# A Mamba time-step projection with the weights stationary in four 32-column parts

**Trace summary.** How to read it: one execution, slowest core, us unless ns; L and a number is a source line. 1 busy time by engine, 2 the same in 40 slices (tenths; PEclk the granted TensorE clock), 3 DMA queues, 4 the chain that set the end, 5 groups by cost and what they waited for, 6 DMA issues and landing times.

```text
span 1425.3 us, 16027 instructions
## 1 busy us (share of the span) xinstructions
PE 1195.7 (84%) x6320; PEld 643.4 (45%) x6321; DVE 311.0 (22%) x623; ACT 201.0 (14%) x385; POOL 115.9 (8%) x129
## 2 busy tenths in 40 slices
PE   2688999999999999999992299999988787787740
PEld 0235666665545455545542244444544444444420
DVE  0101221131122224120018510111111211111128
ACT  2002111012021222100012100110111111111102
POOL 2010000000000002000005100000000000000016
PEclk9778999989999999999996599999999999999975
DMA  9988787747657529652530468877999999999953
GB/s 332 421 339 274 286 343 277 278 163 280 251 206 284 220 71 360 229 188 79 221 118 33 177 252 302 311 278 293 384 407 413 411 414 400 390 412 412 426 205 114
DMA packets 71717, 401.09 MB, mean 281 GB/s; under 512 B 6489, under 2 KB 6713, under 8 KB 39645
## 3 DMA queue, kind: packets, MB, share of 16 engines
q1 hardware_dynamic: 63216, 368.59, 66.1%
q0 software_dynamic: 6944, 23.99, 5.1%
q10 hardware_dynamic: 1520, 7.98, 1.5%
HBM read 394.85 MB, written 17.22 MB: 289 GB/s over the span
## 4 chain that ended last, share of the span: by engine, by line
PE 65%; DMA 26%; DVE 6%; issue 1%; ACT 1%; POOL 0%; SPq 0%; POOLq 0%; DVEq 0%
PE bank L815 20%; DMA arena<-in_w_up_dram 20%; PE bank L892 10%; PE bank L1163 8%; PE bank L819 5%; PE bank L810 5%; DMA arena<-in_w_ada_dram 5%; PE bank L1160 5%; PE bank L1186 4%; PE bank L836 1%; PE bank L1183 1%; PE bank L910 1%; DVE arena L1480 1%; DVE arena L1481 1%; PE bank L1146 1%
## 5 line engine op out<-in xcount | busy, mean ns | idle before, releaser
L815 PE MATMUL bank<-arena 128*128 128x512 f32 x640 | 287.1, 599 | 0.0
L1160 PE MATMUL bank<-arena 128*64 128x256 f32 x1536 | 185.5, 399 | 60.6 <-DMA arena<-in_w_gate_dram 33.2
L815 PEld LDWEIGHTS bank<-arena 128*128 128x128 f32 x640 | 118.7, 191 | 136.5 <-issue 135.2
L1160 PEld LDWEIGHTS bank<-arena 128*64 128x64 f32 x1536 | 112.5, 143 | 138.3 <-DMA arena<-in_w_gate_dram 44.3
L892 PE MATMUL bank<-arena 128*128 128x320 f32 x512 | 142.3, 437 | 3.8 <-DVE arena L1258 3.8
L810 PE MATMUL bank<-arena 128*32 128x512 f32 x768 | 103.0, 679 | 44.2 <-DMA arena<-in_w_ada_dram 32.2
L892 PEld LDWEIGHTS bank<-arena 128*128 128x128 f32 x512 | 97.3, 191 | 50.7 <-issue 7.2
L1163 PE MATMUL bank<-arena 128*128 128x512 f32 x256 | 113.0, 602 | 6.9 <-issue 6.9
L1183 PE MATMUL bank<-arena 128*64 128x512 f32 x384 | 85.0, 595 | 6.0 <-DVE arena L1629 6.0
L1626 DVE SCALAR_TENSOR_TENSOR arena<-bank,arena 128x512 f32<-128x512 f32 x16 | 12.0, 751 | 347.7 <-PE bank L1160 232.7
L1163 PEld LDWEIGHTS bank<-arena 128*128 128x128 f32 x256 | 49.3, 193 | 69.4 <-issue 69.4
(11 more groups left out here) (314 smaller groups left out, 855.4 us busy)
## 6 DMA issues: line engine op xcount, KB each, us to landing
arena<-in_w_ada_dram SPq DMA_DIRECT2D x48, 2048.0 KB, 14.7
arena<-in_w_gate_dram SPq DMA_DIRECT2D x32, 2048.0 KB, 26.3
arena<-in_w_up_dram SPq DMA_DIRECT2D x32, 2048.0 KB, 27.1
arena<-in_w_down_dram SPq DMA_DIRECT2D x32, 2048.0 KB, 26.1
arena<-in_w_in_dram SPq DMA_DIRECT2D x20, 2048.0 KB, 7.8
arena<-in_w_out_dram SPq DMA_DIRECT2D x8, 2048.0 KB, 8.9
arena<-mod_final POOLq DMA_DIRECT2D x6, 1024.0 KB, 11.7
arena<-expert_rows SPq DMA_DIRECT2D x8, 512.0 KB, 7.8
```

Of the source, the lines that this page charges most:

```text
L815: return mm(bank[:, :], lhsT=xT_[:, t, OFF[j]:OFF[j] + P], rhs=w, start=start, stop=stop)
L1160: last = mm(PB[bank][64 * h:64 * h + 64, 0:HALF], lhsT=XeT[:, t0 + t, 0:64], rhs=slots_w[slot][:, t, HALF * h:HALF * h + HALF], start=star ...
```

**Timings so far.**

| what | value |
|---|---|
| median of three runs (lowest to highest) | 1426.71 us (1423.45 to 1427.87) |
| the profiled execution: its time, its span | 1427.36 us, 1425.3 us |
| busy: TensorE matmul, weight load | 84%, 45% of the span |
| busy: VectorE, ScalarE, GpSimd | 22%, 14%, 8% |
| chain that ended last, by engine | TensorE 65%, DMA 26%, VectorE 6% |
| the same by line, the largest | L815 20%, DMA of `w_up` 20%, L892 10%; L910 has 1% |
| granted TensorE clock 282.0 to 295.5 us, DMA share | 1.00, 0.94 |
| granted TensorE clock 295.5 to 309.0 us, DMA share | 0.66, 0.25 |
| granted TensorE clock 309.0 to 312.5 us, DMA share | 0.50, 0.00 |
| granted TensorE clock 312.5 to 316.5 us, DMA share | 0.87, 0.06 |
| granted TensorE clock 316.5 to 320.1 us, DMA share | 1.00, 0.01 |

**Computes.**

```python
D_MODEL, M_HEADS = 2048, 16
# IN_DIM = 5136; SPLITS end at 5120, so dt_raw is the last 16 columns
h = rmsnorm(x, norm1_g[l]) * (1 + scale1) + shift1          # (tokens, 2048), float32
proj = h @ w_in[l]                                          # (tokens, 5136)
u, v, z, xbc, dt_raw = jnp.split(proj, SPLITS, axis=-1)
...
dt = jax.nn.softplus(dt_raw.astype(f32) + dt_bias.astype(f32))   # (tokens, 16)
a = -jnp.exp(a_log.astype(f32))
y, h_final = ssd_scan(xs, dt, a, bm, cm, h0.astype(f32))
...
x = x + gate1 * (jnp.concatenate([gm_out, ssm_out], axis=-1) @ w_out[l])
h = rmsnorm(x, norm2_g[l]) * (1 + scale2) + shift2
x = x + gate2 * hier_moe(h, ...)                            # 16 experts of width 512
```

**Modification.** The `dt` hook makes 16 matmuls instead of 48: the stationary operand is the 128x16 weight tile, placed at columns 0, 32, 64 or 96 of the array by k mod 4, and the moving operand is all 320 tokens of `hT`. Four partial sums thus lie in four 32-partition strips of bank 7, transposed (head by token). ScalarE copies the bank's 128x320 to SBUF (`dtS`). A new hook `ds`, behind `cs`, multiplies it by `strip_sum`, a 128x16 matrix of zeros and ones that VectorE makes once from the identity: three matmuls, which add the four parts and give token by head as before. ScalarE's Exp of the softplus moves into that hook, behind its copies of `cs`. Four semaphores of the final norm become two that existed, with shifted counts.

```diff
--- before.py
+++ after.py
@@ -130,6 +130,7 @@
         modq = take(4, 2, KT)
         hb = take(3, HEADS)
         dtt, adt = take(3, HEADS), take(3, HEADS)
+        strip_sum = take(HEADS)
         spz, spq, spp = take(3, HEADS), take(3, HEADS), take(3, HEADS)
         edc = take(3, 3, HEADS)
         st = take(96)
@@ -155,6 +156,7 @@
         z = at(ZB, 3, 1024)
         VB = ZB + 3072
         v = at(VB, 3, 1024)
+        dtS = at(VB, TOK)
         sq = at(ZB, D)
         vsq = at(MX, 1024)
         TE = VB + 3072
@@ -245,8 +247,9 @@
             sem, ("Pm_ready", "info", "idx_ready", "Xe_in", "XTp", "XeT_v", "XeT_s"))
         sil_out, hid_ready, HTp, hidT_ready, Ye_v, Ye_s, iout_ready, scattered, routed = map(
             sem, ("sil_out", "hid_ready", "HTp", "hidT_ready", "Ye_v", "Ye_s", "iout_ready", "scattered", "routed"))
-        tail_in, fsq, fvar, fstd, out_ready, stored = map(
-            sem, ("tail_in", "fsq", "fvar", "fstd", "out_ready", "stored"))
+        tail_in, fsq, out_ready, stored = map(
+            sem, ("tail_in", "fsq", "out_ready", "stored"))
+        dt_strips_out, strip_ready = map(sem, ("dt_strips_out", "strip_ready"))
         a_ready, dt_abs, indirect_due, Ye_free = map(
             sem, ("a_ready", "dt_abs", "indirect_due", "Ye_free"))
         dve_step, pool_step, iota_int, slotno_ready = map(sem, ("dve_step", "pool_step", "iota_int", "slotno_ready"))
@@ -254,7 +257,7 @@
 
 
 
-        HOOKS = {0: ["dt", "cs"], 1: ["cum"],
+        HOOKS = {0: ["dt", "cs", "ds"], 1: ["cum"],
                  2: ["sa0"], 3: ["sb0"], 4: ["sc0"], 5: ["sd0"], 7: ["se0"], 8: ["sf0", "sa1"],
                  9: ["sb1"], 10: ["sc1"], 11: ["sd1"], 12: ["se1"], 13: ["sf1", "sa2"],
                  14: ["sb2"], 15: ["sc2"], 16: ["sd2"], 17: ["se2"], 18: ["sf2", "mf", "ln"], 19: ["so"],
@@ -669,10 +672,16 @@
             def hook(name):
                 kind, j = name[:2], int(name[2:3]) if name[2:3].isdigit() else 0
                 n = NT[j]
-                if name == "cs":
+                if name == "dt":
+                    act.wait_ge(dtp, 1)
+                    act.activation(dtS, PB[7][:, 0:TOK], ACT.Copy).then_inc(dt_strips_out, 1)
+                elif name == "cs":
                     for k in range(4):
                         act.wait_ge(cs_t, k + 1)
                         act.activation(csto[0:6, k * N:k * N + N], PB[3 + k][0:6, :], ACT.Copy).then_inc(cs_out, 1)
+                elif name == "ds":
+                    act.wait_ge(dt_abs, 1)
+                    act.activation(spq, spz, ACT.Exp, scale=-1.0).then_inc(spe, 1)
                 elif name == "cum":
                     act.wait_ge(cum, 1)
                     for t in range(3):
@@ -718,8 +727,6 @@
                         act.activation(mixT[:, 4 - 4 * j:8 - 4 * j, OFF[t]:OFF[t] + NT[t]],
                                        PB[3 + t][:, :].rearrange("p (c l) -> p c l", c=4)[:, :, 0:NT[t]], ACT.Copy).then_inc(gT_out, 1)
 
-            act.wait_ge(dt_abs, 1)
-            act.activation(spq, spz, ACT.Exp, scale=-1.0).then_inc(spe, 1)
             for n in range(4, 10):
                 for quarter in range(4):
                     if quarter == 3:
@@ -792,8 +799,8 @@
                 act.wait_ge(xf_ready, j + 1)
                 act.wait_ge(xf_pool, j + 1)
                 act.activation(yrow[0:n, 2 * j + 1, :], x1[0:n, j, :], ACT.Square, accum_out=st[0:n, 80 + j:81 + j]).then_inc(fsq, 1)
-                act.wait_ge(fvar, j + 1)
-                act.activation(st[0:n, 86 + j:87 + j], st[0:n, 83 + j:84 + j], ACT.Sqrt).then_inc(fstd, 1)
+                act.wait_ge(var, j + 3)
+                act.activation(st[0:n, 86 + j:87 + j], st[0:n, 83 + j:84 + j], ACT.Sqrt).then_inc(std, 1)
 
 
         @block.tensor
@@ -905,10 +912,16 @@
 
                     pe.wait_ge(modrow_out, 5)
                     pe.wait_ge(small_in, 176)
+                    for k in range(KT):
+                        r = 32 * (k % 4)
+                        last = mm(PB[7][r:r + HEADS, 0:TOK], lhsT=wdt[:, k, :], rhs=hT[:, k, :], start=(k < 4), stop=(k >= KT - 4))
+                    last.then_inc(dtp, 1)
+                elif name == "ds":
+
+                    pe.wait_ge(dt_strips_out, 1)
+                    pe.wait_ge(strip_ready, 1)
                     for t in range(3):
-                        for k in range(KT):
-                            last = mm(PB[7][0:NT[t], 16 * t:16 * t + 16], lhsT=hT[:, k, OFF[t]:OFF[t] + NT[t]], rhs=wdt[:, k, :],
-                                      start=(k == 0), stop=(k == KT - 1))
+                        last = mm(PB[7][0:NT[t], 16 * t:16 * t + 16], lhsT=dtS[:, OFF[t]:OFF[t] + NT[t]], rhs=strip_sum, start=True, stop=True)
                     last.then_inc(dtp, 1)
                 elif name == "cs":
 
@@ -1218,6 +1231,8 @@
             dve.wait_ge(iota_int, 2)
             V.tensor_copy(iota, iota.bitcast(I32))
             V.tensor_copy(tok, tok.bitcast(I32))
+            dve.wait_ge(pe_consts, 1)
+            V.tensor_reduce(strip_sum.unsqueeze(2), ident.rearrange("p (j r) -> p r j", j=4)[:, 0:HEADS, :], AX.X, ALU.add).then_inc(strip_ready, 1)
             dve.wait_ge(ssq, 3)
             V.tensor_scalar(col(3, 3), col(0, 3), 1.0 / D, EPS, ALU.mult, ALU.add).then_inc(var, 1)
             dve.wait_ge(std, 1)
@@ -1278,7 +1293,7 @@
 
             step(V.memset(dtt, 0.0))
             dve.wait_ge(small_in, 176)
-            dve.wait_ge(dtp, 1)
+            dve.wait_ge(dtp, 2)
             for j in range(3):
                 n = NT[j]
                 last = V.tensor_tensor(dtt[0:n, j, :], PB[7][0:n, 16 * j:16 * j + 16], hb[0:n, 0, :], ALU.add)
@@ -1639,8 +1654,8 @@
             def finish(j):
                 n = NT[j]
                 dve.wait_ge(fsq, j + 1)
-                V.tensor_scalar(col(83 + j, 1, n), col(80 + j, 1, n), 1.0 / D, EPS, ALU.mult, ALU.add).then_inc(fvar, 1)
-                dve.wait_ge(fstd, j + 1)
+                V.tensor_scalar(col(83 + j, 1, n), col(80 + j, 1, n), 1.0 / D, EPS, ALU.mult, ALU.add).then_inc(var, 1)
+                dve.wait_ge(std, j + 3)
                 step(V.reciprocal(col(89 + j, 1, n), col(86 + j, 1, n)))
                 V.scalar_tensor_tensor(x1[0:n, j, :], x1[0:n, j, :], col(89 + j, 1, n), gfin[0:n, :], ALU.mult, ALU.mult).then_inc(out_ready, 1)
 
```

**Estimate beforehand.** TensorE was taken as the bound at the hook: strips 2.2, transposes 2.0, summing matmuls 0.7, eight matmuls 3.4 and gaps 0.3 make 8.6 us instead of 20.9, saving 12.2. Forecast 1414.5 us, range 1410 to 1420.

**Effect.** The edit saved 1.1% of the run time.

| | median | lowest to highest |
|---|---|---|
| before (4 runs) | 1426.82 us | 1423.45 to 1427.87 |
| changed (4 runs) | 1410.23 us | 1409.51 to 1411.53 |

The ratio is 0.9891, with a 95% interval of 0.9878 to 0.9903: faster by 16.6 us (14 to 17). The profiled span went from 1425.3 to 1407.5 us.

The account below looks back on a forecast made before the run.

Parts of the forecast that it names:

- The size at the hook: From the projection's start to the end of the eight matmuls: 8.6 us instead of 20.9, 12.2 us saved.
- The strips work side by side: New projection at the hook: eight groups of four records take about 2.2 us; one after another 8.7 us, time 1421.
- The clock: At the hook the granted clock, before 0.66 and 0.50, stays at 1.00; the 12.2 us saving depends on it.
- The softplus and the copy stay hidden: Behind the projection: ScalarE's copy hides behind the transposes; softplus, about 6 us, perhaps 1.3 more, ends before its user.
- that nothing but the hook would move: Behind the hook: TensorE is the bound until far into the layer, so the 12.2 us saving should reach the end.
- The rival that did not come: Freed time is lost again as waits for expert weights, whose DMA holds 20% of the chain: 1426; within 0.3%, chance 0.07.

**Why the prediction held on the hook and missed the size of the whole.**

The main cause of the measured outcome is the projection itself. The stretch over it went from 31.19 to 18.82 us, 12.4 of the 16.6 us gained; with the rest of the diff alone, the old projection kept, the kernel took 1425.99 us beside 1425.32 of before.

- **The size at the hook.** Forecast: 12.2 us saved, 8.6 us left from the start of the projection to the end of the eight matmuls behind it. Measured: 12.4 saved, 8.32 left. The terms were 2.2 us for the projection in strips, 2.0 for the 16 transposes, 0.7 for the three summing matmuls, 3.4 for the eight matmuls and 0.3 for gaps; the chain of waits shows 2.28, 1.84, 0.57, 3.63 and no gap.
- **The strips work side by side.** This was read from the matmuls of the adaLN modulation, which stand in the same four 32-column strips: 32 records of 512 columns in 3.57 us. It was right: with the swap of operands but all in one column part, the same records take 8.75 us instead of 2.28 and the kernel 1417.28 us. The Trainium skill, TensorEngine Tiling (Array Packing), section Performance Considerations, names this very recipe, stationary-streaming swap plus column tiling, for a small free dimension of the moving operand; the trace agrees, and 8.75/2.28 = 3.8 comes close to the up to 4 times that its section Overview states for a dimension of at most 32.
- **The clock.** The forecast counted on a clock of 1.00 through the hook, and that is what came. How much of the gain this is was not split in it. Spreading the old 48 matmuls between wide ones, none left out, kept the clock at 1.00 and shortened the stretch by 5.4 us. Swapping the operands in one column part kept it too and gave 5.7 us (31.19 to 25.48), hardly more. So nearly half of the hook's gain is the clock (5.4 us), the other half is the strips (6.7 us), and the swap by itself, with its summing step, is worth about 0.3 us beyond the clock.
- **The softplus and the copy stay hidden.** Right: the copy (0.44 us) runs under the transposes; the softplus takes 7.0 us, a table load of 1.28 us on ScalarE partly in it, and ends 3.6 us ahead of its user.
- **What failed: that nothing but the hook would move.** The forecast carried the hook's saving unchanged to the end, and so came out 4.3 us too high, with the result at the very lower end of its range. The step that was missing is the place of code. The change makes TensorE's program 116 instructions shorter (loads and matmuls together), and all that stands behind moves. At the entry to the expert loop TensorE had stood for 6.1 us with no partner shown; in the changed kernel the stand is 1.4 us, six matmul records later. The stretch there shrank from 41.70 to 36.89 us. With the same number of instructions put back as tiny matmuls in an idle time ahead of the loop, the changed kernel stood for 6.83 us again and took 1414.98 us. The kernel before, with 144 such instructions put into the same idle time, stood for 1.41 us and took 1423.01. So it is the place, not the length; nor is it that the idle time was filled, since it was in both.
- **What TensorE stands for is its code.** The profile's queue of instruction transfers carries 28 packets in the kernel before, 16.4 KB each, and between two of them, over the kernel before from 308 to 744 us, TensorE runs 256 instructions on average (4099 in 16 intervals). In the traces of all seven kernels one such packet starts 3.5 to 4.2 us behind TensorE's branch into the expert's code, takes 0.9 us, and TensorE starts, or goes on, 1.5 to 1.7 us after it has landed. The packet comes in the kernels with a short stand as well. There five or six matmul records run before TensorE stops for it; in the others not one does. So the fetch is not saved, but covered in part: from the branch to the end of the stand it is 6.07 us before and 6.17 in the changed kernel. An estimate from the pace behind the stand (58 records in 25.07 us): six records done ahead are 2.6 of the 4.8 us. The rest goes with the clock: the work behind the stand starts with 4.3 us at 0.50 before and has 1.00 throughout in the changed kernel. The two moves that lead to a short stand, 116 instructions taken out and 144 put in, lie 260 apart. The Trainium skill, Runtime: NRT & Kernel Launch, section Instruction fetch mechanics, says that code is refilled in blocks of 16 KiB, 256 instructions, and that a taken branch to code outside the blocks at hand waits for a fetch. The packets' size, the 256 instructions between them and the packet at the end of every stand agree. Why the packet starts only 3.5 to 4.2 us behind the branch was not seen.
- **What was given back.** In one quarter some 100 us behind the hook the clock dips in the changed kernel, in 12 transposes and four small matmuls behind a wait for ScalarE, and 1.6 us are lost. The windows over this work, first before, then changed (granted clock third from the end):

```profile
413.90:416.40 2.50, 2.44 (x21) 2.46 (x22) 0.01 (x1) 0.90 (x2) 0.00 (x0) 1.00 0.03 7
```

```profile
398.20:402.60 4.40, 4.31 (x22) 4.11 (x23) 0.25 (x1) 1.48 (x3) 0.00 (x0) 0.61 0.01 2
```

  The dip shows in all four kernels whose clock held at the hook (0.58 to 0.62) and in none of the three where it fell there. Why the two go together stays open. Such dips are not fixed to a kernel's work: at a like wait some 70 us later the kernel before and the changed one have 0.88 over 14.1 us, and the swap without strips and the changed kernel with matmuls added have 1.00 over 12.5 us, 1.6 us less.
- **The rival that did not come.** The forecast's way to no gain was that the freed time is lost again as waits for the expert weights. All that follows the first expert's gate and up matmuls took 574.3 us before and 575.2 in the changed kernel, so at most 0.9 us went there.
- **The sum.** 12.4 + 4.8 - 1.6 = 15.6 us. The profiled executions differ by 17.8; 3.3 us of that arise before the changed code runs, and the three experiments that keep the 48 old matmuls also reached that point 2.4 to 3.2 us earlier than the profiled kernel before. So the medians' 16.6 us and the sum's 15.6 differ by 1 us. Beside the experiments, the kernel before had medians of 1425.3 and 1425.8, which leaves 15.1 to 15.5 us. That the result still lies in the range, 0.2 us above its lower bound, is luck: 4.8 us came from a place that the forecast did not look at, and 1.6 went the other way.

**What to carry to other kernels.**

A projection to a few columns, as here 16, is worth trying with the weights stationary and the tokens moving, and in as many column strips as fit: without the strips, most of what the swap gains here is that the clock holds, which interleaving the old small matmuls with wide ones gains as well. Look at the granted clock of a run of small matmuls and of what stands behind it before pricing its removal. When a change alters an engine's instruction count ahead of a branch or a loop, compare the idle time with no partner there in both traces, look for a packet of the instruction queue at its end, and test it by adding instructions in an idle time, before crediting or blaming the change.

**What the runs showed of the hardware that was not expected.**

- TensorE was busy for all of 13.4 us with 16-column matmuls and its clock still fell from 1.00 (2.4 GHz) to 0.50 (1.2 GHz), some 4 us in:

```profile
297.60:299.60 2.00, 2.00 (x20) 2.00 (x19) 0.00 (x0) 0.00 (x0) 0.00 (x0) 1.00 0.57 234
299.60:301.60 2.00, 2.00 (x13) 2.00 (x12) 0.00 (x0) 0.00 (x0) 0.00 (x0) 0.56 0.03 12
301.60:303.60 2.00, 2.00 (x11) 2.00 (x11) 0.00 (x0) 0.00 (x0) 0.00 (x0) 0.50 0.00 0
```

  These are windows of the kernel before: the same work comes 20 matmul records in 2 us at first and 11 later. With the same small matmuls between wide ones the clock held.
- The place of a branch's code in TensorE's program was worth 2 to 5 us of 1420, once for each launch: a packet of code came some 3.5 to 4.2 us behind the branch in every trace, and the place of the code decided whether none, five or six matmul records could run until then.
